# Down products of two gated MLPs: eight block products replaced by seven

### What does this kernel compute?

```python
def conv_gated_ffn(h, w_up, conv_w, conv_b, w_down):
    seq = h.shape[1]
    u = h @ w_up
    pad = CONV_WIDTH // 2
    u_pad = jnp.pad(u, ((0, 0), (pad, pad), (0, 0)))
    u = conv_b + sum(u_pad[:, j:j + seq] * conv_w[j] for j in range(CONV_WIDTH))
    gate, val = jnp.split(u, 2, axis=-1)
    return (jax.nn.silu(gate) * val) @ w_down

def reference(...):
    mem_n = rms_norm(mem, mem_norm)
    for l in range(DEPTH):
        h = rms_norm(x, mix_norm[l])
        ...
        x = x + memory_cross_attention(rms_norm(x, cross_norm[l]), mem_n, ...)
        x = x + conv_gated_ffn(rms_norm(x, ffn_norm[l]), ffn_w_up[l], ffn_conv_w[l],
                               ffn_conv_b[l], ffn_w_down[l])
    return x
```

### Which lines change?

Only the down products change. The 512 tokens, the inner chunks of a part and the 1024 columns are each cut in two (tokens 0-255 and 256-511, even and odd chunks, columns 0-511 and 512-1023), and the eight block products are replaced by seven in Strassen's scheme, in the form in which sums run on in PSUM. The gated values stay raw in GX (four blocks and one combination at a time); GpSimd forms the sums of operands while the up product runs and four differences of weight quarters, in place in the quarters QW0 to QW3. Each product then splits its operand (ScalarE to SHI, VectorE to SLO, 128 x 1536 or 128 x 1280) and its weights, in two pieces of at most three chunks. A product has 36 (first part) or 30 (second part) matmuls. VectorE adds two banks at a time to X after each product, and the norm behind the first layer's MLP is computed from column halves. The store of the result follows the new order.

```diff
-    GHI = [sb(f"GHI{k}", [P, SEQ], R0 + 2048 * k, F32R) for k in range(12)]
-    GLO = [sb(f"GLO{k}", [P, SEQ], R0 + 24576 + 2048 * k, F32R) for k in range(12)]
-    CG = [sb(f"CG{i}", [P, SEQ], R0 + 49152 + 2048 * i) for i in range(2)]
-    CV = [sb(f"CV{i}", [P, SEQ], R0 + 53248 + 2048 * i) for i in range(2)]
-    SG = [sb(f"SG{i}", [P, SEQ], R0 + 57344 + 2048 * i) for i in range(2)]
+    FB = 118784
+    GX = sb("GX", [P, 5, 6, 256], FB)
+    SHI = [sb(f"SHI{i}", [P, 6, 256], FB + 30720 + 12288 * i, F32R) for i in range(2)]
+    SLO = [sb(f"SLO{i}", [P, 6, 256], FB + 36864 + 12288 * i, F32R) for i in range(2)]
+    CG = [sb(f"CG{i}", [P, SEQ], FB + 55296 + 2048 * i) for i in range(2)]
+    CV = [sb(f"CV{i}", [P, SEQ], FB + 59392 + 2048 * i) for i in range(2)]
+    SG = [sb(f"SG{i}", [P, SEQ], FB + 63488 + 2048 * i) for i in range(2)]
+    QW = [sb(f"QW{i}", [P, 6, 512], o) for i, o in enumerate((FB + 67584, FB + 79872, 16384, FB + 55296))]
+    XN1 = sb("XN1", [P, NT, D], FB + 43008)
+    SQH = sb("SQH", [P, 512], FB + 24576)
+    SEVEN = ((0, 0, 4, True, 0, 0), (0, 1, 6, True, 1, 1), (0, 0, 4, False, 0, 1), (2, 1, 6, False, 0, 1),
+             (1, 0, 4, False, 1, 1), (3, 1, 2, True, 0, 0), (0, 0, 4, False, 1, 0))
+    SEVEN_RAW = (0, 4, 4, 0, 2, 1, 3)
+    SEVEN_DIFF = (None, 0, 2, None, 4, None, 6)
...
-            gemm(f"dn{l}{h}", a["ffn_w_down"][l], halves, c0, c1, NT)
+            seven_gemm(f"dn{l}{h}", a["ffn_w_down"][l], c0, c1)
...
+    def load_quarter(e, name, x):
+        w, k0, n, _ = seven[name]
+        r, c = ((0, 0), (0, 1), (1, 1), (1, 0))[x]
+        src = w[k0 * P:(k0 + 2 * n) * P, c * 512:c * 512 + 512].rearrange("(p r q) n -> r q p n", r=2, q=P)
+        e.dma_start(QW[x][:, 0:n, :], src[r]).then_inc(S(f"quarter_in{x}"), 16)
...
+        if i in seven_piece:
+            name, q, p, a0, a1 = seven_piece[i]
+            if SEVEN_DIFF[q] is None:
+                A.e.wait_ge(*quarter_in(name, SEVEN[q][0]))
+            else:
+                A.e.wait_ge(*at(name, "wdif", SEVEN_DIFF[q] + p + 1))
+            A.e.activation(WHI[place(i)][:, 0:a1 - a0, :], QW[SEVEN[q][0]][:, a0:a1, :], ACT.Copy).then_inc(S("w_hi"), 1)
...
+    def seven_pe(T, name, up):
+        e = T.e
+        w, k0, n, i0 = seven[name]
+        for q, (_, part_of, bank, fresh, _, _) in enumerate(SEVEN):
+            if q >= 2:
+                e.wait_ge(*at(name, "slo", q - 1))
+                e.wait_ge(*at(name, "ev", q - 1))
+            if fresh:
+                for b in (bank, bank + 1):
+                    if seven_before[name, b] is not None:
+                        other, m = seven_before[name, b]
+                        e.wait_ge(*at(other, "ev", m))
+            for p, (a0, a1) in enumerate(((0, 3), (3, n))):
+                i = i0 + 2 * q + p
+                if q < 2:
+                    e.wait_ge(*at(up, "slo", 2 * a1 - 1 + q))
+                e.wait_ge(S("w_lo"), i + 1)
+                for t in range(2):
+                    for m in range(a0, a1):
+                        for r, (wt, ht) in enumerate(((WHI, SHI), (WHI, SLO), (WLO, SHI))):
+                            mm = e.matmul(PS[:, bank + t, :], ht[part_of][:, m, t * P:t * P + P],
+                                          wt[place(i)][:, m - a0, :], start=(fresh and m == 0 and r == 0),
+                                          stop=(m == n - 1 and r == 2), skip_group_check=not fresh)
+                mm.then_inc(sem(name, "done"), 1)
+    def seven_operand_act(A, name, q):
+        n = seven[name][2]
+        A.e.wait_ge(*at(name, "done", 2 * q))
+        A.e.activation(SHI[SEVEN[q + 1][1]][:, 0:n, :], GX[:, SEVEN_RAW[q + 1], 0:n, :], ACT.Copy)\
+            .then_inc(sem(name, "shi"), 1)
+    def seven_operand_dve(V, name, q):
+        n, x = seven[name][2], SEVEN[q + 1][1]
+        V.e.wait_ge(*at(name, "shi", q))
+        V.e.tensor_tensor(SLO[x][:, 0:n, :], GX[:, SEVEN_RAW[q + 1], 0:n, :], SHI[x][:, 0:n, :].bitcast(F32), ALU.subtract)\
+            .then_inc(sem(name, "slo"), 1)
+    def seven_sum_dve(V, name, q):
+        _, _, bank, _, t, c = SEVEN[q]
+        V.e.wait_ge(*at(name, "done", 2 * q + 2))
+        if q >= 3:
+            V.e.wait_ge(*at(name, "ev", q))
+        x = X[:, 2 * t:2 * t + 2, c * 512:c * 512 + 512]
+        V.e.tensor_tensor(x, x, PS[:, bank:bank + 2, :], ALU.add).then_inc(sem(name, "ev"), 1)
+    def seven_act(A, name, up):
+        n, i0 = seven[name][2:]
+        A.e.wait_ge(*at(up, "sdif", 4 * n))
+        for q in range(7):
+            split_hi(A, i0 + 2 * q + 3)
+            if 1 <= q < 6:
+                seven_operand_act(A, name, q)
+            split_hi(A, i0 + 2 * q + 4)
+    def seven_dve(V, name):
+        i0 = seven[name][3]
+        for q in range(7):
+            if q >= 1:
+                seven_sum_dve(V, name, q - 1)
+            split_lo(V, i0 + 2 * q + 3)
+            if 1 <= q < 6:
+                seven_operand_dve(V, name, q)
+            split_lo(V, i0 + 2 * q + 4)
+        seven_sum_dve(V, name, 6)
+    def seven_sums_pool(G, up, gi):
+        e = G.e
+        x = lambda j: GX[:, j, gi, :]
+        e.wait_ge(*at(up, "g", 2 * gi + 2))
+        e.tensor_tensor(x(4), x(2), x(3), ALU.add).then_inc(sem(up, "sdif"), 1)
+        e.tensor_tensor(x(2), x(0), x(2), ALU.subtract).then_inc(sem(up, "sdif"), 1)
+        e.wait_ge(*at(up, "slo", 2 * gi + 2))
+        e.tensor_tensor(x(4), x(4), x(0), ALU.subtract).then_inc(sem(up, "sdif"), 1)
+        e.wait_ge(*at(up, "sdif", 4 * gi + 3))
+        e.tensor_tensor(x(0), x(1), x(4), ALU.subtract).then_inc(sem(up, "sdif"), 1)
+    def seven_weights_pool(G, name, d):
+        e = G.e
+        n, i0 = seven[name][2:]
+        to, by, read_by = ((0, 1, 0), (0, 2, 1), (1, 2, None), (0, 3, 2))[d]
+        for x in {0: (0, 1), 1: (2,), 2: (), 3: (3,)}[d]:
+            e.wait_ge(*quarter_in(name, x))
+        for p, (a0, a1) in enumerate(((0, 3), (3, n))):
+            if read_by is not None:
+                e.wait_ge(S("w_lo"), i0 + 2 * read_by + p + 1)
+            e.tensor_tensor(QW[to][:, a0:a1, :], QW[by][:, a0:a1, :], QW[to][:, a0:a1, :], ALU.subtract)\
+                .then_inc(sem(name, "wdif"), 1)
+    def seven_pool(G, up, name):
+        n = seven[name][2]
+        for gi in range(n - 1):
+            seven_sums_pool(G, up, gi)
+        seven_weights_pool(G, name, 0)
+        seven_sums_pool(G, up, n - 1)
+        for d in (1, 2, 3):
+            seven_weights_pool(G, name, d)
...
+    def square_halves_act(A, name, tag):
+        for n, (t, c, done) in enumerate([(t, 1, 5) for t in range(NT)] + [(t, 0, 6 + t // 2) for t in range(NT)]):
+            A.e.wait_ge(*at(name, "ev", done))
+            if n > 0:
+                A.e.wait_ge(*at(tag, "sq", n))
+            o = (0, 12)[c] + t
+            A.e.activation(SQH[:, :], X[:, t, c * 512:c * 512 + 512], ACT.Square, accum_out=SM[:, o:o + 1])\
+                .then_inc(sem(tag, "sq"), 1)
+    def norm_halves_dve(V, tag):
+        for t in range(NT):
+            half_var_dve(V, tag, t)
+        V.wait_mine()
+        for t in range(NT):
+            var_tile_dve(V, tag, t)
+            if t >= 1:
+                scale_tile_dve(V, tag, t - 1, XN1)
+        scale_tile_dve(V, tag, NT - 1, XN1)
...
@@ -1722,16 +1913,23 @@
             dst = (CG if b < 2 else CV)[b % 2]
             cc = c if b < 2 else FC + c
             if gi > 0:
-                A.e.wait_ge(*at(name, "lo", 2 * (gi - 1) + b % 2 + 1))
+                A.e.wait_ge(*at(name, "g", 2 * (gi - 1) + b % 2 + 1))
+            elif (h, b) == (1, 0):
+                A.e.wait_ge(*at(f"dn{l}0", "wdif", 8))
+                A.e.wait_ge(S("w_lo"), seven[f"dn{l}0"][3] + 12)
             A.e.activation(dst[:, :], PS[:, b, :], ACT.Identity, scale=convw(l, 1, cc),
                            bias=col("ffn_conv_b", l * 44 + cc)).then_inc(sem(name, "main"), 1)
             if b < 2:
                 A.e.wait_ge(*at(name, "ev", n + 1))
                 A.e.activation(SG[b][:, :], CG[b][:, :], ACT.Silu).then_inc(sem(name, "silu"), 1)
             else:
-                A.e.wait_ge(*at(name, "g", 2 * gi + b - 1))
-                A.e.activation(GHI[2 * gi + b - 2][:, :], SG[b - 2][:, :], ACT.Copy).then_inc(sem(name, "hi"), 1)
+                if b == 2:
+                    A.e.wait_ge(*at(name, "g", 2 * gi + 1))
+                else:
+                    A.e.wait_ge(*at(name, "sdif", 4 * gi + 1))
+                A.e.activation(SHI[b - 2][:, gi, :], GX[:, (0, 4)[b - 2], gi, :], ACT.Copy).then_inc(sem(name, "hi"), 1)
         return evac
     def up_dve(V, l, h):
@@ -1751,10 +1949,14 @@
                 i = 2 * gi + b - 2
                 V.e.wait_ge(*at(name, "silu", i + 1))
                 V.e.wait_ge(*at(name, "ev", n + 1))
-                V.e.tensor_tensor(SG[b - 2][:, :], SG[b - 2][:, :], CV[b - 2][:, :], ALU.mult).then_inc(sem(name, "g"), 1)
+                halves2 = lambda ap: ap.rearrange("p (t k) -> p t k", t=2)
```

(147 more changed lines are left out.)

13 lines of the change are left out of this document (6 added, 7 removed).

### Where does the old version spend its time?

How to read it: one execution, slowest core, us unless ns; L and a number is a source line. 1 busy time by engine, 2 the same in 40 slices (tenths; PEclk the granted TensorE clock), 3 DMA queues, 4 the chain that set the end, 5 groups by cost and what they waited for, 6 DMA issues and landing times.

```text
span 1786.0 us, 29514 instructions
## 1 busy us (share of the span) xinstructions
PE 1726.1 (97%) x12913; PEld 1417.9 (79%) x12913; DVE 953.3 (53%) x1260; ACT 766.3 (43%) x1181; POOL 181.0 (10%) x183
## 2 busy tenths in 40 slices
PE   7998899899999999999999999999999999999999
PEld 6877777778888788888887887668887788888887
DVE  5477666446353566425644445975434456634552
ACT  5243554536553444314433235864654434412440
POOL 2001322130100000000000221540010000000000
PEclk9999999999999999999999999999999999999999
DMA  7210000142322232332222222003431233232331
GB/s 249 83 47 1 4 4 27 51 169 101 118 94 61 81 95 95 109 103 72 95 96 94 94 93 71 1 1 118 142 118 48 71 94 95 94 118 71 95 106 60
DMA packets 96444, 149.26 MB, mean 84 GB/s; under 512 B 3479, under 2 KB 50170, under 8 KB 96314
## 3 DMA queue, kind: packets, MB, share of 16 engines
q1 hardware_dynamic: 94727, 142.29, 24.3%
q0 software_dynamic: 1296, 4.95, 0.9%
q10 hardware_dynamic: 291, 0.12, 0.0%
HBM read 145.25 MB, written 2.10 MB: 82 GB/s over the span
## 4 chain that ended last, share of the span: by engine, by line
PE 85%; DVE 6%; ACT 5%; issue 2%; DMA 2%; POOL 1%; POOLq 0%; SPq 0%; DVEq 0%; ACTq 0%
PE PS L372 70%; PE PS L1648 1%; DVE SS L1941 1%; PE PS L1617 1%; PE PS L960 1%; PE PS L686 1%; DVE WLO L338 1%; PE PS L1111 1%; PE PS L1073 1%; ACT WHI L332 1%; DVE AT L1953 1%; PE PS L1772 1%; PE PS L1792 1%; PE PS L1097 1%; DMA WRAW<-ab_w_in 1%
## 5 line engine op out<-in xcount | busy, mean ns | idle before, releaser
L338 DVE TENSOR_TENSOR WLO<-WRAW,WHI 128x2048 fp32r<-128x2048 f32 (+2 forms) x130 | 292.2, 2250 | 434.3 <-ACT WHI L332 434.3
L332 ACT ACTIVATE WHI<-WRAW 128x2048 fp32r<-128x2048 f32 (+1 forms) x131 | 246.5, 1882 | 398.3 <-PE PS L372 368.8
L372 PE MATMUL PS<-HIS,WHI 128*128 128x512 f32 x856 | 334.0, 390 | 3.7 <-DVE LOS L2116 2.1
L372 PE MATMUL PS<-HIS,WLO 128*128 128x512 f32 x856 | 333.1, 389 | 0.0
L372 PE MATMUL PS<-LOS,WHI 128*128 128x512 f32 x856 | 333.0, 389 | 0.0
L372 PE MATMUL PS<-WHI,HIS 128*128 128x512 f32 x608 | 240.5, 396 | 0.1
L372 PE MATMUL PS<-WLO,HIS 128*128 128x512 f32 x608 | 237.2, 390 | 0.0
L372 PE MATMUL PS<-WHI,LOS 128*128 128x512 f32 x608 | 237.0, 390 | 0.0
L372 PEld LDWEIGHTS PS<-HIS,WHI 128*128 128x128 f32 x856 | 160.6, 188 | 38.5 <-issue 5.0
L372 PEld LDWEIGHTS PS<-LOS,WHI 128*128 128x128 f32 x856 | 160.7, 188 | 33.3 <-issue 0.2
L372 PEld LDWEIGHTS PS<-HIS,WLO 128*128 128x128 f32 x856 | 160.7, 188 | 33.3
(11 more groups left out here) (310 smaller groups left out, 2391.0 us busy)
## 6 DMA issues: line engine op xcount, KB each, us to landing
WRAW<-ffn_w_up SPq DMA_DIRECT2D x88, 512.0 KB, 4.7
WRAW<-ffn_w_down SPq DMA_DIRECT2D x20, 1024.0 KB, 5.0
WRAW<-cross_wkv SPq DMA_DIRECT2D x16, 1024.0 KB, 5.0
WRAW<-diff_w_in SPq DMA_DIRECT2D x12, 1024.0 KB, 5.1
WRAW<-ab_w_in SPq DMA_DIRECT2D x10, 1024.0 KB, 6.1
WRAW<-cross_wq SPq DMA_DIRECT2D x8, 1024.0 KB, 5.1
WRAW<-cross_wo SPq DMA_DIRECT2D x8, 1024.0 KB, 5.0
X<-x SPq DMA_DIRECT2D x8, 512.0 KB, 5.2
```

The costliest lines, as they stand in the source:

```text
L332: A.e.activation(part(WHI[place(i)], i), part(WRAW[i % 2], i), ACT.Copy).then_inc(S("w_hi"), 1)
L338: V.e.tensor_tensor(part(WLO[place(i)], i), part(WRAW[i % 2], i), part(WHI[place(i)], i).bitcast(F32), ALU.subtract).then_inc(S("w_lo"), 1)
L372: mm = e.matmul(o, l, r, start=(si == 0 and kk == 0 and q == 0), stop=(si == len(steps) - 1 and kk == nk - 1 and q == 2))
```

### How fast was the old version?

| | |
|---|---|
| three runs, median (lowest to highest) | 1792.35 us (1786.2 to 1796.47) |
| profiled execution, time / span | 1787.84 us / 1786.0 us |
| granted TensorE clock, mean | 0.996 of full speed |
| TensorE matmul busy | 1726.1 us, 97% |
| VectorE busy | 953.3 us, 53% |
| ScalarE busy | 766.3 us, 43% |
| GpSimd busy | 181.0 us, 10% |
| share of TensorE in the chain that ended last | 85% |

### What was predicted before the run?

The prediction took TensorE to bound both gated MLPs; its terms, -30 + 19 + 4 + 3 = -4 us, gave 1788 us, range 1776 to 1805.

### What happened to the run time?

New time over old: 1.0256, so slower.

The changed kernel took 1837.29 us, median of four runs (1834.04 to 1838.73), against 1790.72 us for the kernel before on the same chip: 1.0256 times, 95% interval 1.0222 to 1.029, slower by some 47 us. The profiled execution has a span of 1835.0 us, 49.0 us more than before.

The account below looks back on a forecast made before the run.

Parts of the forecast that it names:

- A matmul left out is worth its full time: Gated MLPs' unbroken TensorE run: each omitted matmul saves 0.2269 us; 132 fewer over two layers save 30 us.
- The late start of product two: Start of each down product: TensorE idles 4 to 5.4 us awaiting the third weight piece, four times, 19 us.
- GpSimd's pace: Weight differences in the down products: the next one waits for a split, then takes about 4.4 us a piece.
- Later products leave VectorE some 6.5 us of work in 8.2, which fits: Later products of each down product: VectorE's 6.5 us of work was claimed to fit in 8.2 us.
- product three starts perhaps 0.5 to 1.5 us late: 4 us: Product three of each down product: starts 0.5 to 1.5 us late through the next weight difference, 4 us.
- The strongest way to slower: Down products: GpSimd's differences and VectorE's splits delay each other, most products a microsecond late, about 1806 us; slower overall 0.18.
- The norm behind layer 0 and the end: After layer 0, a two-bank sum and four late scalings add 2 us; the last store adds 1 us.

### Why was the prediction wrong?

The forecast was 1788 us, 4 us less than before; measured were 1837.29 us, 1.0256 times the kernel before.

The main cause of the loss is that GpSimd's long weight differences hold up VectorE's subtractions. While they ran, a VectorE subtraction of 128x1536 with both inputs in SBUF took up to 5.0 us instead of 1.75, so that VectorE, which splits weights and operands for every product, became what TensorE waits for: from product two to product four each down product lost 11.3 to 13.5 us, 49.4 us in all. In the first of them five subtractions in a row took 22.4 us instead of 8.8, and 13.5 us were lost. With the last three differences moved to VectorE and nothing else changed, the kernel took 1790.7 us (1.0005 of before, 0.9991 to 1.002). With the differences cut to one column it took 1787.15 us; with four unneeded full-length differences per down product added to that, beside which VectorE never stood idle for a result of GpSimd's until product four had begun, in any of the four down products, it took 1815.21 us. These four account for 28 of the 50 us; the other 22 come with two more long differences and with VectorE's wait of 3.8 us for the second difference, which no run takes apart.

Step by step:

- "A matmul left out is worth its full time", 132 of them 30 us: held where TensorE sets the pace. In the kernel with the differences on VectorE the restarts from product three to product seven come 8.16 us or 6.80 to 7.00 us apart, 0.5 us beyond the matmuls in all four down products.
- The late start of product two, forecast 4 to 5.4 us, 19 us in all: held, 3.95 and 4.75 us, 17.4 us in all. It stands in every kernel run but the one with extra matmuls in the pauses, 3.3 to 4.8 us each, and it alone takes more than half of what the seven products save. (The forecast's own durations give 12.0 us and not 12.2 us from TensorE's start to the third weight piece; 12.1 us were measured, 728.94 to 741.08.)
- GpSimd's pace, forecast about 4.4 us a piece: 4.39 us on average. Right in size, but for the wrong reason: alone the piece of 128x1536 takes 3.5 us, and the rest is lost to VectorE.
- "Later products leave VectorE some 6.5 us of work in 8.2, which fits": this step failed, and with it "product three starts perhaps 0.5 to 1.5 us late: 4 us". The durations were those of VectorE alone. Beside GpSimd's differences the same work of a product took some 15 us, as TensorE's restarts at 741.21, 756.15 and 771.01 in the changed kernel show. In place of 4 us stand 49.4.
- The strongest way to slower was named rightly, VectorE and GpSimd holding each other up, but sized at a microsecond a product and 1806 us. A subtraction can lose nearly the length of one GpSimd instruction: 5.0 - 1.75 = 3.25 us beside instructions of 3.5 us, 2.29 - 1.75 = 0.54 us beside instructions of 0.73 us.
- The clock was left out. TensorE's granted clock fell to the half level behind most pauses. Where VectorE sets the pace this costs nothing: with extra matmuls in the pauses the clock rose from 0.982 to 0.993, the products restarted at the same moments up to product four, and the kernel took 1833.68 us. Behind the last pause the slow clock costs up to 2.8 us a down product, 6.4 us in all.
- The norm behind layer 0 and the end, forecast 2 and 1 us: 4.2 and 1.2 us. Of the norm's 4.2 us some 1.5 come from a 2.29 us weight split of the next product that VectorE had begun just before the last sum (sum at 979.81, TensorE done at 978.3).

By the Trainium skill (SBUF — State Buffer, section "Who interferes with whom") a VectorE instruction with two SBUF inputs contends with a GpSimd instruction that reads SBUF. By the Trainium skill (SBUF — State Buffer, section "SBUF: two separate sides") whichever of the two starts first keeps the shared ports for its whole instruction. The traces agree in what is hit (subtractions from SBUF 1.75 to 5.0 us, the sum with an input in PSUM 1.21 us throughout) and roughly in the size of the loss: VectorE lost up to 3.25 us beside differences of 3.50 us, and with unneeded differences cut into instructions of 128x256 GpSimd's took 0.74 us or 0.74 + 1.52 = 2.26 us beside VectorE subtractions of 1.75 us in the first down product, and none anything between.

### What carries over to other kernels?

Work handed to an idle GpSimd is not free when VectorE is doing two-input SBUF work at the time: price it at GpSimd's own time, plus nearly one GpSimd instruction for each VectorE instruction that runs beside it, and see whether VectorE still fits the time of the engine it feeds. Here the same differences done by the busy VectorE, at 1.75 us a piece of 128x1536 instead of 3.5 us on the idle GpSimd, made the kernel 46.6 us shorter. And a scheme that saves matmuls has to be charged for its start: with the sharing gone, the seven products still only drew level with the eight, since the wait before the second product (17.4 us over four down products), the slow clock behind it (7.4 us), the norm (4.2 us) and the end (1.2 us) eat the 30 us.

### What did the runs show of the hardware?

- Which engine loses more goes by the length of the instructions: beside GpSimd differences of 3.5 us VectorE's subtractions took up to 2.9 times as long (5.0 us) and GpSimd's differences up to 1.4 times (5.02 us). Beside ones of 0.73 us VectorE's took 1.3 times as long (2.29 us), and GpSimd's, where they were held up, 3 times (2.26 us).
- The long GpSimd differences and VectorE's SBUF subtractions together take about the sum of their times alone: 741.21 to 769.33 in the changed kernel is 28.1 us, for six differences of 3.5 us and some five subtractions of 1.75 us, 29.8 us, although VectorE stood idle for 3.8 us of them.
- A short instruction can wait for a long one: in the kernel with one column per difference, GpSimd's one-column instructions took 0.19 us alone and up to 1.57 us beside a VectorE subtraction of 1.75 us.
- Behind pauses of 3.2 to 4.9 us TensorE's clock was mostly, not always, at the half level: after the 3.15 us pause at 1800.47 it stood at 0.50 for 6 us, after the 3.16 us pause at 950.81 at 1.00.
